# Gathering tokens for the experts from whole fp32 rows in place of split halves, with one more place for expert weights

**Profiler page.** The page is one execution under the profiler, slowest core; times in us unless marked ns, Lnnn a source line. Parts: engine busy times, 40 slices in busy tenths (PEclk is TensorE's granted clock), DMA queues, the critical chain, the costliest instruction groups (busy, mean ns, idle before and its releaser), DMA issues. The chain is left out here.

```text
span 1063.8 us, 19005 instructions
## 1 busy us (share of the span) xinstructions
PE 960.0 (90%) x7790; PEld 774.5 (73%) x7790; DVE 481.7 (45%) x805; ACT 472.1 (44%) x714; POOL 21.6 (2%) x39
## 2 busy tenths in 40 slices
PE   5999999999978999897669999999999789899875
PEld 5998899899865555563368988998998655565443
DVE  5446775567752213121254567655585622121112
ACT  6455555465433333322354565565654333333211
POOL 1010100000000000000000100000000000000000
PEclk9999999999989999998889999999999899999987
DMA  8644544556866999999945245535668499999994
GB/s 279 218 141 158 165 159 159 199 189 230 344 267 263 419 420 419 419 418 420 382 151 195 101 159 165 198 120 198 247 254 361 168 364 419 419 419 419 419 418 169
DMA packets 85479, 293.36 MB, mean 276 GB/s; under 512 B 16976, under 2 KB 17040, under 8 KB 60816
## 3 DMA queue, kind: packets, MB, share of 16 engines
q1 hardware_dynamic: 85392, 292.12, 71.7%
HBM read 291.05 MB, written 1.05 MB: 275 GB/s over the span
## 5 line engine op out<-in xcount | busy, mean ns | idle before, releaser
L1079 ACT ACTIVATE w_high<-weight_ring 128x1024 fp32r<-128x1024 f32 x168 | 176.8, 1060 | 212.0 <-PE ps_a L686 153.5
L1347 DVE TENSOR_TENSOR w_low<-weight_ring,w_high 128x1024 fp32r<-128x1024 f32 x168 | 202.9, 1226 | 140.7 <-ACT w_high L1079 140.1
L684 PE MATMUL ps_a<-xnT_high,w_high 128*128 128x256 f32 x704 | 203.1, 289 | 4.2 <-DVE xnT_low L1353 4.2
L686 PE MATMUL ps_a<-xnT_high,w_low 128*128 128x256 f32 x704 | 200.6, 285 | 0.0
L685 PE MATMUL ps_a<-xnT_low,w_high 128*128 128x256 f32 x704 | 200.2, 284 | 0.0
L684 PEld LDWEIGHTS ps_a<-xnT_high,w_high 128*128 128x128 f32 x704 | 134.8, 192 | 7.0 <-DVE xnT_low L1353 4.9
L685 PEld LDWEIGHTS ps_a<-xnT_low,w_high 128*128 128x128 f32 x704 | 135.1, 192 | 0.5 <-issue 0.5
L686 PEld LDWEIGHTS ps_a<-xnT_high,w_low 128*128 128x128 f32 x704 | 134.5, 191 | 0.0
L1716 DVE TENSOR_TENSOR y_lo<-ps_b,y_hi 128x512 fp32r<-128x512 f32 x64 | 44.3, 692 | 153.0 <-ACT y_hi L1318 150.4
L1049 PEld LDWEIGHTS ps_b<-fold,h 128*128 128x128 f32 x512 | 70.3, 203 | 34.4 <-issue 24.4
L1280 ACT ACTIVATE h<-ps_b 128x512 f32<-128x512 f32 x64 | 38.2, 597 | 115.3 <-PE ps_b L972 115.3
(11 more groups left out here) (326 smaller groups left out, 1508.9 us busy)
## 6 DMA issues: line engine op xcount, KB each, us to landing
weight_ring<-in_w_in_dram SPq DMA_DIRECT2D x64, 1024.0 KB, 5.3
units_over_splits<-in_w_dram SPq DMA_DIRECT2D x60, 1024.0 KB, 17.2
units_over_attention<-in_w_dram SPq DMA_DIRECT2D x48, 1024.0 KB, 16.1
weight_ring<-in_w_dram SPq DMA_DIRECT2D x40, 1024.0 KB, 15.6
units_over_branches<-in_w_dram SPq DMA_DIRECT2D x30, 1024.0 KB, 15.6
weight_ring<-in_w_branch_dram SPq DMA_DIRECT2D x12, 1024.0 KB, 5.7
unit_over_gates<-in_w_dram SPq DMA_DIRECT2D x10, 1024.0 KB, 17.2
weight_ring<-in_w_out_dram SPq DMA_DIRECT2D x8, 1024.0 KB, 6.8
```

What stands on the lines that cost most here:

```text
L684: mm(dst, wh, xh, start=row == 0 and s % 2 == 0, stop=False, skip_group_check=True)
L686: last = mm(dst, wl, xh, start=False, stop=row == rows - 1, skip_group_check=True)
L1079: A(mix_buf(whi, i), mix_raw(i), ACT.Copy).then_inc(hi_ready, 1)
L1347: v.tensor_tensor(mix_buf(wlo, i), mix_raw(i), mix_buf(whi, i).bitcast(F32), ALU.subtract).then_inc(lo_ready, 1)
```

**Timings so far.**

| | before |
|---|---|
| median time | 1061.05 us |
| profiled execution | 1065.5 us, span 1063.8 us |
| TensorE, matmul busy | 960.0 us (90%) |
| TensorE, weight load busy | 774.5 us (73%) |
| VectorE busy | 481.7 us (45%) |
| ScalarE busy | 472.1 us (44%) |
| HBM read over the span | 291.05 MB, 275 GB/s |
| mean granted TensorE clock | 0.968 |

**Reference program.**

```python
def hier_moe_block(x, norm_g, w_rg, b_rg, w_re, b_re, w1, w3, w2):
    xn = rms_norm(x, norm_g).reshape(n_tok, d)
    ...
    combine = jnp.zeros((n_tok, N_EXPERTS), jnp.float32).at[
        jnp.arange(n_tok)[:, None], flat_idx].add(e_w)
    hid = jax.nn.silu(jnp.einsum("nd,edf->nef", xn, w1)) * jnp.einsum("nd,edf->nef", xn, w3)
    hid = hid * combine.astype(hid.dtype)[:, :, None]
    y = jnp.einsum("nef,efd->nd", hid, w2)
    return x + y.reshape(bsz, s, d)

def reference(...):
    for l in range(DEPTH):
        x = mixer_block(x, positions, ...)
        x = hier_moe_block(x, ...)
    return x
```

**Patch.** The normalised x is kept as one fp32 tile per token tile. The gather multiplies it with the selection matrix as plain fp32, two matmuls per feature block; the two VectorE instructions that made the low halves are gone. The tile that held a low half is no longer needed, and the layout gains a place over the transposed normalised x of the mixer, loaded last of the places ahead, when the output projection has ended. The ring has 19 places.

```diff
     r = two.again()
-    xn_second = [r.sb(f"xn_second_{n}", [P, D], F32R) for n in ("hi", "lo")]
+    unit_aT = r.sb("unit_over_xnT", [P, UNIT])
     t.selT = [r.sb(f"selectT{i}", [P, HALF, SEQ], F32R) for i in range(2)]
     units_branch = r.sb("units_over_branches", [P, 3, UNIT])
-    xn_first = [r.sb("xn_first_hi", [P, D], F32R)]
+    xn_first = r.sb("xn_first", [P, D])
...
-    xn_first.append(r.sb("xn_first_lo", [P, D], F32R))
-    t.xn_hi, t.xn_lo = ([first, second] for first, second in zip(xn_first, xn_second))
+    t.xn = [xn_first, r.sb("xn_second", [P, D])]
...
-    t.ring += [split_[i] for i in (0, 3, 1, 4, 2, 5)]
+    t.ring += [split_[i] for i in (0, 3, 1, 4, 2, 5)] + [unit_aT[:, :]]
...
                     for n in range(14, PLACES):
-                        sp.wait_ge(part_used, MIX_PARTS - SPLITS + 2 * ((n - 14) // 2 + 1))
+                        sp.wait_ge(part_used, min(MIX_PARTS, MIX_PARTS - SPLITS + 2 * ((n - 14) // 2 + 1)))
                         load_unit(sp, n)
...
             def rows(dst, k):
                 for tt in range(NT):
-                    for part in (t.xn_hi, t.xn_lo):
-                        last = mm(dst, part[tt][:, k * P:(k + 1) * P], t.sel[:, tt, :, 0, :],
-                                  start=tt == 0 and part is t.xn_hi, stop=tt == NT - 1 and part is t.xn_lo)
+                    last = mm(dst, t.xn[tt][:, k * P:(k + 1) * P], t.sel[:, tt, :, 0, :].bitcast(F32),
+                              start=tt == 0, stop=tt == NT - 1)
                 return last
...
-            A(grouped(t.xn_hi[0][:, :]), t.x[:, 0, :].rearrange("p (q k) -> p k q", k=NK), ACT.Copy,
-              scale=t.rs[:, 0:1]).then_inc(xn_hi_done, 1)
+            A(grouped(t.xn[0][:, :]), t.x[:, 0, :].rearrange("p (q k) -> p k q", k=NK), ACT.Copy,
+              scale=t.rs[:, 0:1]).then_inc(xn_done, 1)
...
-            A(t.xn_hi[1][:, :], t.xg[:, :], ACT.Copy, scale=t.rs[:, 1:2]).then_inc(xn_hi_done, 1)
+            A(t.xn[1][:, :], t.xg[:, :], ACT.Copy, scale=t.rs[:, 1:2]).then_inc(xn_done, 1)
...
-            dve.wait_ge(xn_hi_done, 1)
-            v.scalar_tensor_tensor(out=grouped(t.xn_lo[0][:, :]), in0=t.x[:, 0, :].rearrange("p (q k) -> p k q", k=NK),
-                                   scalar=t.rs[:, 0:1], in1=grouped(t.xn_hi[0][:, :].bitcast(F32)), op0=ALU.mult,
-                                   op1=ALU.subtract).then_inc(xn_lo_done, 1)
...
-            dve.wait_ge(xn_hi_done, 2)
-            v.scalar_tensor_tensor(out=t.xn_lo[1][:, :], in0=t.xg[:, :], scalar=t.rs[:, 1:2],
-                                   in1=t.xn_hi[1][:, :].bitcast(F32), op0=ALU.mult,
-                                   op1=ALU.subtract).then_inc(xn_lo_done, 1)
```

More of the change, by code:

```diff
@@ L419, in layer @@
     most_counted = S("most_counted")
-    xn_hi_done, xn_lo_done = S("xn_hi_done"), S("xn_lo_done")
+    xn_done = S("xn_done")
     logits_done, gexp_in, gexp_done, er_in, er_done, picked, counted, rounds_ready = (S(n) for n in (
@@ L949, in first_rows @@
             def first_rows():
-                pe.wait_ge(xn_hi_done, NT)
-                pe.wait_ge(xn_lo_done, NT)
+                pe.wait_ge(xn_done, NT)
                 pe.wait_ge(sel_ready, NT)
```

**Effect.** Run time went up by 0.54%.

The changed kernel takes 1066.95 us (median of 15 runs, 1060.62 to 1071.21) against 1061.05 us before (15 runs, 1055.38 to 1064.84). The ratio is 1.0054 with a 95% interval of 1.0034 to 1.0075: slower by about 5.7 us.

The account below looks back on a forecast made before the run. The DMA was taken to set the expert stage's time, with its start and the units left to load deciding. Per layer -2.5 + 3.1 + about 0.6 = +1.2 us; two layers +2.4, so 1063.5 us, range 1057 to 1070.

Parts of the forecast that it names:

- The total: Whole kernel: 1063.5 us, +2.4 over two layers, range 1057 to 1070; chances faster 0.12, same 0.60, slower 0.28.
- The extra place: Before the expert stage: one more 1 MB unit per layer loads while the DMA idles, taking 2.5 us off the loading.
- The dropped VectorE pass: Ahead of the first gather: the 1.28 us low-half pass goes, about 0.6 us of it exposed, so the stage starts earlier.
- The first gather: Ahead of the first expert: 32 passes, each costing twice, 9.7 us in place of 6.0, so 3.7 us later per layer.
- 12 passes of 0.43 us and 4.8 us: First gather: 12 passes in some 5 us at the low clock, the other 20 in about 4.8 us.
- The later gathers: Expert stage: 24 per layer add about 11 us of TensorE, nearly all within its end wait; about 0.6 us shows.
- without a gap: Expert stage, kernel before: the DMA moves 420 GB/s continuously and sets the time.
- Its way to slower: End of each layer: longer gathers use up TensorE's wait and it ends about 5 us late, 1071 us; slower 0.28.

**Why the prediction came out where it did, and the term that failed.**

The main cause: plain fp32 gathers cost about 12 us, half in the first gather of each layer, which stands alone ahead of the experts, and half in the later ones, most of it in those of the second batch, which slow the freeing of places at the start of the loads; the extra place with the dropped VectorE pass gives back only 7. With every gather in the four fp32r passes per block of the kernel before, without the low-half pass and with the extra place, the kernel took 1054.82 us (ratio 0.9933, 0.9920 to 0.9946); with the first gather alone plain 1060.47 us (0.9988); with the later ones alone plain 1060.37 us (0.9989); the changed kernel, with both, takes 1066.95 us (1.0054, 1.0034 to 1.0075).

- **The total.** The forecast was 1063.5 us in a range of 1057 to 1070, no change that counts at 0.60 and slower at 0.28. The time lies in the range, on the slow side of it: +5.7 us where +2.4 was forecast. That it is no further off is in part luck: place and dropped pass came out 0.9 us better than forecast and the first gather 1.6 us cheaper, which hides 2.5 of the 4.7 us that the later gathers cost beyond the forecast.
- **The extra place, 2.5 us per layer: right.** The loads of the changed kernel run 184.11 and 184.13 us in the two layers from their restart to the end of TensorE's last wait for a unit, without the extra place 186.67 and 186.53 us. One 1 MB unit at 420 GB/s is the difference.
- **The dropped VectorE pass, 0.6 us per layer: right.** From the last routing instruction to the first gather it is now 1.82 us in both layers, where it was 2.50 and 2.49. Place and pass together were forecast at 6.2 us for two layers and measured 7.1.
- **The first gather, 3.7 us later per layer: right in its mechanism, and a little high.** Up to the first expert it grew from 7.24 and 7.63 us to 9.95 and 11.03, by 2.7 and 3.4 us, and stands alone ahead of the experts. Timed alone it cost 5.8 us for two layers. The forecast's own terms, 12 passes of 0.43 us and 4.8 us, add up to 9.96 and not to 9.7, so a growth of 4.0 us. The doubling per pass held at the low clock (0.85 us for a plain product, 0.43 for two fp32r passes) and nearly at full clock (0.44 against 0.24). Worked out from the granted clock (0.82 over 9.95 us, 0.74 over 11.03), the low level took some 3.6 us of it in the first layer, where the forecast had allowed 5, and 5.7 in the second. The Trainium skill, "FP8 and Floating Point Precision", section TensorE Precision Notes, gives true fp32 four passes through the array; the trace agrees, as the 0.85 us of a plain product are four times the 0.21 of a single fp32r pass at the same clock.
- **The later gathers, hidden in TensorE's wait at the end, about 0.6 us per layer: the step that failed.** Timed alone they cost 5.9 us for two layers, 2.9 per layer; 1.6 and 1.3 us of it are seen in the loads of the two layers when both kernels have 20 places to load ahead (186.67 and 186.53 us with plain gathers, 185.06 and 185.25 before), and the rest wasn't located in the changed kernel's own trace. The wait at the end did shrink, from 11.2 to 4.0 us, as the forecast had it. But that wait is at the end, and what can be located arises at the start. The loads begin the stage with every place full and must live on places that TensorE frees; the plain products of one feature block between two experts delay the next one by some 0.4 us. So in the 30 us that begin 5 us behind the restart the loads moved 399 GB/s in place of 418 in the first layer and 404 in place of 417 in the second; later they run at about 420 in both kernels, so what was not loaded then is not made up. The test is by batch: with only the second batch's 8 gathers plain the ratio rises from 0.9933 to 0.9973; with only the 16 of the third and fourth batches plain it is 0.9931. A part of that rise can be the clock, which fell early in the second layer in the profile with the second batch plain (0.95, loads at 371 GB/s); at a clock of 1.00, in the first layer, the loads took 1.6 us longer than with the third and fourth batches plain. The forecast saw that the loads ran "without a gap" in the kernel before and took this as given for the kernel after.
- **The other side of the forecast.** Its way to slower was that TensorE would end each layer late. That isn't what happened: TensorE still waits 4.0 us for a unit at the end of each layer.

Without the extra place the changed kernel took 1068.31 us, only 1.4 us more, though its loads took 2.5 us longer in each layer. Its runs had the higher mean granted clock (median 0.979 against 0.974); runs at the same clock, 0.977, are 3.9 to 5.0 us apart, so at equal clock the place pays about what the loads say. Open are what set the clock, and where the later gathers' cost beyond some 3 us in the loads lies.

**What to carry to other kernels.**

Where a ring of places for data loaded ahead starts a stage full, the loads are bound by the pace of the engine that uses the data, here TensorE, until it has freed enough places: work put between the first uses of the ring costs load time even if that engine waits at the end of the stage. Here 8 gathers lengthened early in the stage cost 0.40% and 16 later ones nothing. So ask of each added microsecond in which part of the stage it lies; moving it behind the first turns of the ring, which was not tried here, is the thing to try. A product that stands alone on the path, like a first gather, is paid in full, and at the low clock at double: 0.85 us for a plain product against 0.44 at full clock.

**What the runs showed of the hardware that was not expected.**

**The spread of the changed kernel goes with the clock.** Its 15 runs lie between 1060.62 and 1071.21 us, and the slowest had a mean granted clock of 0.971 (span 1069.5), the fastest 0.981 (span 1058.9). The low level is half speed (0.85 us against 0.44 for a plain product), so the slowest spent 2 x 0.029 x 1069.5 = 62 us at it and the fastest 40 us; half of the difference, 10.9 us, is all of the difference of 10.6 us between the spans. So a single profile of this kernel is no measure of half a per cent. Across kernels the mean clock says less: two runs of the kernel before took 1061.29 us at 0.973 and 1061.45 at 0.964. In its trace the clock is low (0.66 from 482.36 to 487.36 us) among TensorE's waits for units, where the loads set the pace. The Trainium skill, "TensorE: Matmul & The Clock Gate", section What's actually happening, calls the number of matmuls that run ahead of the full clock run-variable; the trace agrees, as the same first gather took 9.95 us in the first layer of the changed kernel (granted clock 0.82) and 11.03 us in the second (0.74).

**The clock can fall again inside a stage that has just begun.** With the first gather in fp32r passes and the later ones plain, the clock went to full speed before the first expert and fell back while the third expert ran. Windows of that kernel:

```profile
320.00:325.00 5.00, 4.21 (x52) 3.07 (x51) 2.73 (x9) 3.65 (x7) 0.00 (x0) 1.00 0.12 23
325.00:330.00 5.00, 4.36 (x36) 2.73 (x40) 0.45 (x2) 0.70 (x2) 0.00 (x0) 0.78 0.97 397
330.00:335.00 5.00, 5.00 (x36) 2.04 (x28) 0.77 (x2) 2.26 (x4) 0.00 (x0) 0.88 0.83 257
```

The third expert's matmuls took 3.53 us there in place of the 1.93 of the changed kernel:

```profile
327.65 3.53 PE L973 MATMUL ps_b<-units_over_attention,XT 128*32 128x256 f32 x32
...
331.88 1.93 PE L969 MATMUL ps_b<-units_over_attention,XT 128*32 128x256 f32 x32
```

The loads fell to 257 GB/s, as few places came free. The changed kernel kept a clock of 1.00 from 319 to 354 us. The plain gathers are not needed for the fall: with every gather in fp32r passes the second layer shows it at its third expert,

```profile
848.42:853.42 5.00, 5.00 (x45) 1.99 (x37) 0.00 (x0) 1.67 (x3) 0.00 (x0) 0.72 0.98 365
```

but not the first layer, and none of the profiles with a plain first gather shows it. Why it comes is open. It makes the trace of the later gathers alone look worse (186.57 and 187.21 us of loads, against 182.55 and 184.87 with every gather in fp32r passes) than their share in the changed kernel, 1.6 us in the first layer (186.67 against 185.06, both with 20 places).
